# Encoder layer on 8 cores: the residual stream loaded as channels by tokens, its norm applied behind the first products, and the steps behind them in another order

## Chip, cores and metric

One Trainium2 chip; the program runs on all 8 NeuronCores, each with its own 64 of the 512 tokens, and no core speaks with another. The time is the device time in microseconds (us) of the slowest core.

## The reference, cut to what matters

```python
h = rmsnorm(x, norm_mix_g)                     # x (512, 1024): x * rsqrt(mean(x*x) + eps) * g
aq, ak, av, dq, dk, dv, dz, db, da, mq, gates = split(h @ w_in)
y_attn = windowed_gqa(rmsnorm(aq), rmsnorm(ak), av, sink, bias)      # |i-j| <= 128
q, k, v = silu(dwconv_centred(concat(dq, dk, dv), conv_w))           # 5 taps over the tokens
y_dn  = rmsnorm(gated_delta_rule(l2norm(q), l2norm(k), v, both directions)) * silu(dz)
y_mem = cross_attention(rmsnorm(mq), rmsnorm(mem) @ mem_w_kv)
x = x + (sum_b sigmoid(gate_b) * (y_b @ w_br_b)) @ w_out
x = x + (silu(a) * b) @ w_down,   [a|b] = dwconv_centred(rmsnorm(x) @ w_up)
```

## The kernel before, in words

Each core makes the output of its own 64 tokens. For the delta rule it needs keys and values of every token, so the projection to them (1024 channels) is done by every core for all tokens: 548 token columns (`XW`, with the halos of the convolution), in two banks of 274 (`BANK_W`). Everything else is done for the own tokens, or for these and their neighbours.

`walk_order()` (line 293) writes one list of steps, `ORDER`. Each of the five engines has a loop over this list and does its share of each step, in the order of the list, with semaphores between them. So what stands in the list ahead of a step also stands ahead of it in each engine's queue.

The steps at the head of the list, before:

- `("xn", t)`: one of five tiles of x (128 tokens by 1024 channels, tile `xt`). ACT squares it and sums (L1528), DVE makes the mean (L1729), ACT takes the root (L1424), DVE inverts it (L1734) and multiplies the tile by the root and by the gain `g_mix` (L1816). The gain comes by a DMA that repeats its one row over 128 partitions.
- `("x", t)`: TensorE transposes the tile (L841, permutation from `cst`), ACT rounds the result to `hT_hi` (L1538) and DVE writes what was lost into `hT_lo` (L1756).
- `("hown",)`, `("hkey",)`: POOL copies the own tokens (`ho`, `he`, L2144, L2147) and the tokens of the attention keys (`hkey_hi`, `hkey_lo`, L2159) out of them.
- `("piece", ("dn", c), ...)`, c = 0 to 7: 48 matmuls (L951: hi by hi, lo by hi, hi by lo, for 8 rows of blocks and 2 banks). A unit of weights (512 KB, tile `raw`) is rounded by ACT to `w_hi` (L1401) and DVE writes the rest to `w_lo` (L1695), in steps named by the table `SPLITS`; three units of `w_hi` exist at a time. `product_out` takes the sums out of the banks: ACT multiplies by the middle tap (the "tap", L1457, to `dnc`), DVE adds four more taps, each read from the bank (L1768), and ACT applies silu to the unit before (L1438, L1440, to `dns`).
- the memory tokens (`mem`): `("mxn", m)` is their norm (DVE L1822), `("mx", m)` their transposes, placed behind dn 2 to dn 5.
- `("bap",)`: gates of the delta rule (L914), copied out by ACT; then `("zq",)`: 8 units for z and the own queries (L881, L885) with the transposes `("nat", 0, t)` of the keys (L1223 and L841) between; then `("akv",)`, attention keys and values (L957). `("dnnorm", 0)` normalises the keys: POOL squares them (L2165), DVE sums, root, inverse (L1734), scaling by DVE (L1866) and POOL (L2170); then they are transposed again (`("kT",)`).
- `am` (attention and memory queries, L881 and L885), `mkv` (L961), and so on: from here two lists are woven, the "lane" of the delta rule's inversion steps (`levw`, `levy`, L1033, L1047; DVE's `wx` L2007, `yx` L2019) and the "fill" of products. `("anorm",)` sums squares of attention queries, keys and values on DVE (L1749, L1750) and ACT takes the root in the same step.

The matmul banks of the products are a ring of four (`G_N`), so a dn unit starts when the banks of the unit two before it are free. The weight ring has 5 places at first (`RAW_N`). SP issues every DMA, in the order of use.

## Time and profile before

| | us |
|---|---|
| median of 3 runs (468.55 to 482.79) | 469.06 |
| the profiled execution | 467.94 |
| its span, slowest core (core 4) | 466.2 |
| PE busy, share of the span | 410.3, 88% |
| DVE busy | 224.6, 48% |
| ACT busy | 143.4, 31% |
| POOL busy | 71.4, 15% |

All times of the rows further down are of core 4, in us from the start of its span. Engines: PE is TensorE's matmul, PEld its weight load, DVE VectorE, ACT ScalarE, POOL GpSimd, SP the engine that issues the DMAs. A row that merges several instructions gives their first start and the time to the last end. The bracket at a row's end is the idle time ahead of it and what ended that.

### The profile page before, as it was taken

Reading aid. Unit: us, or ns where it says so; the run is one execution under the profiler, and the core shown is the slowest. Engines: PE = TensorE matmul, PEld = TensorE weight load, DVE = VectorE, ACT = ScalarE, POOL = GpSimd, SP = SyncE. Lnnn points to the kernel's source line nnn. Section 1 sums busy time; section 2 is a strip of 40 time slices with the busy share of each in tenths; the row PEclk is TensorE's granted clock in tenths of the full one; section 3 lists DMA queues with packets and bytes.
Section 4 is the critical chain, followed back from the end, with each engine's and each line's share of the span. In section 5 each row is a group of like instructions: output and inputs, shape, how many; then the busy total and the mean of one; then the engine's idle time right before and its main releaser. Section 6 shows DMA issues by size and latency. Waiting matters only on the chain.

```text
span 466.2 us, 14734 instructions; the slowest of 8 cores (452.1 to 466.2 us)
## 1 busy us (share of the span) xinstructions
PE 410.3 (88%) x6582; PEld 267.5 (57%) x6582; DVE 224.6 (48%) x491; ACT 143.4 (31%) x314; POOL 71.4 (15%) x76
## 2 busy tenths in 40 slices
PE   1579999978798699999999889888798799999996
PEld 1479999438544477776556555547455554444531
DVE  1766896317614587853595652355413110333430
ACT  3734782336442343131232130100003122433420
POOL 0250000022510060143541144000000000000000
PEclk9999999998989799999999999999899989999999
DMA  8983212363144122239241127943699999999921
GB/s 181 328 297 103 92 54 82 128 210 116 47 158 160 48 91 92 93 92 278 102 136 49 53 88 245 373 155 94 219 315 316 355 313 332 331 342 315 380 110 24
DMA packets 23705, 85.07 MB, mean 182 GB/s; under 512 B 2627, under 2 KB 3419, under 8 KB 23515
## 3 DMA queue, kind: packets, MB, share of 16 engines
q1 hardware_dynamic: 23643, 84.14, 54.9%
q8 instruction: 52, 0.85, 0.8%
q14 instruction: 10, 0.08, 0.1%
HBM read 83.85 MB, written 0.27 MB: 180 GB/s over the span
## 4 chain that ended last, share of the span: by engine, by line
PE 73%; DVE 11%; issue 6%; DMA 5%; ACT 4%; SPq 0%; DVEq 0%; ACTq 0%
PE g_bank L881 15%; PE g_bank L951 11%; PE g_bank L885 8%; PE g_bank L961 5%; PE d_bank L1033 4%; PE d_bank L1047 4%; PE g_bank L864 4%; PE g_bank L871 3%; PE d_bank L841 3%; DMA raw<-in_stream 2%; DMA xt<-in_xs 2%; PE g_bank L873 2%; PE d_bank L849 1%; PE d_bank L1110 1%; DVE sc L1946 1%
## 5 line engine op out<-in xcount | busy, mean ns | idle before, releaser
L1047 PEld LDWEIGHTS d_bank<-wx,yx 64*64 64x64 f32 x768 | 25.5, 138 | 23.8 <-issue 22.3
L1047 PE MATMUL d_bank<-wx,yx 64*64 64x64 f32 x768 | 28.9, 225 | 9.3 <-DVE wx L2007 6.7
L1768 DVE SCALAR_TENSOR_TENSOR dnc<-g_bank,par,dnc 128x270 f32<-128x270 f32 x64 | 29.0, 494 | 14.6 <-ACT dnc L1457 13.7
L1695 DVE TENSOR_TENSOR w_lo<-raw,w_hi 128x1024 fp32r<-128x1024 f32 x18 | 23.1, 1288 | 25.8 <-ACT w_hi L1401 25.8
L881 PE MATMUL g_bank<-raw,ho 128*32 128x512 f32 x232 | 32.1, 612 | 2.1 <-DVE dnc L1768 1.1
L1033 PEld LDWEIGHTS d_bank<-yx,nn 64*64 64x64 f32 x800 | 25.4, 134 | 11.7 <-issue 9.6
L2019 DVE TENSOR_TENSOR yx<-yx,d_bank 128x512 f32<-128x512 f32 x24 | 16.5, 686 | 30.2 <-PE d_bank L1051 25.0
L1033 PE MATMUL d_bank<-yx,nn 64*64 64x64 f32 x800 | 28.7, 221 | 0.4 <-DVE yx L2019 0.2
L951 PE MATMUL g_bank<-hT_hi,w_hi 128*128 128x274 f32 x128 | 27.8, 300 | 1.3 <-DVE hT_lo L1756 1.3
L2007 DVE TENSOR_TENSOR wx<-d_bank,cst 128x512 f32<-128x512 f32 x25 | 17.2, 687 | 24.1 <-PE d_bank L1033 24.1
L2094 DVE SCALAR_TENSOR_TENSOR u_c<-d_bank,par,u_c 128x64 f32<-128x64 f32 x44 | 9.5, 277 | 39.7 <-ACT u_c L1669 39.7
L951 PE MATMUL g_bank<-hT_lo,w_hi 128*128 128x274 f32 x128 | 27.6, 297 | 0.0
L951 PE MATMUL g_bank<-hT_hi,w_lo 128*128 128x274 f32 x128 | 27.2, 295 | 0.0
L1051 PE MATMUL d_bank<-yx,wx 64*64 64x64 f32 x640 | 24.5, 226 | 1.5 <-issue 1.5
L1401 ACT CAST w_hi<-raw 128x1024 fp32r<-128x1024 f32 x18 | 18.7, 1046 | 21.9 <-DMA raw<-in_stream 11.5
L841 PE MATMUL d_bank<-cst,xt 128*128 128x128 f32 x40 | 9.8, 426 | 16.7 <-DVE xt L1816 16.7
L951 PEld LDWEIGHTS g_bank<-hT_hi,w_hi 128*128 128x128 f32 x128 | 20.9, 196 | 2.3 <-DVE hT_lo L1756 1.7
L1051 PEld LDWEIGHTS d_bank<-yx,wx 64*64 64x64 f32 x640 | 21.3, 139 | 0.1
L951 PEld LDWEIGHTS g_bank<-hT_lo,w_hi 128*128 128x128 f32 x128 | 21.1, 197 | 0.0
L951 PEld LDWEIGHTS g_bank<-hT_hi,w_lo 128*128 128x128 f32 x128 | 21.0, 195 | 0.0
L885 PE MATMUL g_bank<-raw,he 128*32 128x256 f32 x232 | 18.7, 387 | 0.0
L1669 ACT ACTIVATE u_c<-d_bank,par 128x64 f32<-128x64 f32 x44 | 14.2, 402 | 14.2 <-PE d_bank L852 14.2
(428 smaller groups left out, 838.2 us busy)
## 6 DMA issues: line engine op xcount, KB each, us to landing
raw<-in_stream SPq DMA_DIRECT2D x67, 512.0 KB, 4.5
raw_more<-in_stream SPq DMA_DIRECT2D x29, 512.0 KB, 8.7
raw_late<-in_stream SPq DMA_DIRECT2D x21, 512.0 KB, 10.0
raw_hi<-in_stream SPq DMA_DIRECT2D x18, 512.0 KB, 9.1
raw_chain<-in_stream SPq DMA_DIRECT2D x9, 512.0 KB, 8.8
xt<-in_xs SPq DMA_DIRECT2D x5, 512.0 KB, 11.0
cst<-in_consts SPq DMA_DIRECT2D x1, 1519.5 KB, 18.2
mx<-in_mem SPq DMA_DIRECT2D x1, 1024.0 KB, 7.8
```

The lines of the kernel that those rows point to most:

```text
L841: last = nc.tensor.transpose(bank[:, i * rows:(i + 1) * rows], src, perm)
L864: last = mm(bank[OWN * h + q:OWN * h + q + 32, :], act_[:, kt, q:q + 32], w[:, 512 * h:512 * h + 512], start=first, stop=final)
L881: last = mm(bank[OWN * h + q:OWN * h + q + 32, :], own[:, q:q + 32], w[:, 512 * h:512 * h + 512], start=first, stop=final)
L885: last = mm(beside[32 * j:32 * j + 32, 0:256].rearrange("p (g c) -> p g c", g=2), borders, columns[:, j // 2, j % 2], start=first, stop=final)
L951: last = mm(banks[b][:, 0:BANK_W], w[:, k, :], x_[:, kt, b * BANK_W:(b + 1) * BANK_W], start=start, stop=stop)
L961: last = mm(banks[b][:, :], x_[:, kt, b * P:(b + 1) * P], w[:, k, :], start=start, stop=stop)
L1033: last = mm(bank[half_rows[1 - g], h * CHUNK:(h + 1) * CHUNK], nn[half_rows[g], b, h, :], yx[half_rows[g], b, 1, h, :], start=True, stop=True)
L1047: last = mm(banks[0][half_rows[1 - g], cols], yx[r, b, 0, h, :], wx[r, b, h, :], start=True, stop=True)
L1051: last = mm(banks[1][r, cols], wx[r, b, h, :], yx[r, b, 0, h, :], start=True, stop=True)
L1401: copy(hi_of(u), raw_of(u)).then_inc(hi_made, 1)
L1695: v.tensor_tensor(lo_of(u), raw_of(u), hi_of(u).bitcast(F), ALU.subtract).then_inc(lo_made, 1)
L1768: ins = v.scalar_tensor_tensor(y, g_filled(fg + b)[:, j:j + n], param("conv", j * 12 + (c + 4) % 12), y, ALU.mult, ALU.add)
```

## The change

- x comes as channels by tokens: each core's 548 columns, transposed by the host, with the gain of each channel in the first 8 columns of the same array, in four loads of 590 KB (the last 491 KB). No transposes, no `g_mix`, no norm ahead of the product: `hT_hi` is x times the gain of its channel, rounded (ACT), `hT_lo` what is left (DVE). The first unit of weights is loaded ahead of x. The first product waits channel block by channel block (step `("xs", t)`).
- The norm is one factor for each token. Its squares are made by POOL, ACT and DVE (`x_sq`), summed by TensorE with a matrix of ones (`ssa`), turned so that a root can be taken (`ssb`), turned back and spread over all partitions (`ssc`, into the tile `rs`), all inside unit dn 1.
- Behind each dn product DVE multiplies the two banks by `rs` into `dnq` (tokens by `rs`, 274 columns each); this frees the banks. The taps are then 544 columns at once from `dnq`: one on ACT, four on DVE. DVE also multiplies the gates' product by `rs`; `ho` and `he` are scaled by POOL; attention keys and values are scaled as ACT copies them (`ssk`, three columns of factors).
- The steps stand in another order: `bap` ahead of dn 7, attention keys and values (`akv`) directly behind dn 7, then z and the own queries. The transposes of `mem` stand behind dn 6 and behind the second zq unit, its roots for both halves are one. The split of a weight unit stands inside DVE's work for dn 1 to dn 7. The squares of attention keys and values are steps of their own, the roots `a`, `mq`, `mk` are steps behind their sums. The weight ring has 6 places.

The core of the diff:

```diff
-CONV_W = BANK_W - 2 * HALO
-XT = 5
+CONV_W = XW - 2 * HALO
...
-RAW_N, HI_N = 5, 3
+RAW_N, HI_N = 6, 3
...
-PARTS = {"mkv": 6} | {kind: 2 for kind in OWN_KINDS}
+PARTS = {"dn": 4, "mkv": 6} | {kind: 2 for kind in OWN_KINDS}
...
-    order = [("xn", 0), ("xn", 1), ("x", 0), ("xn", 2), ("x", 1), ("xn", 3), ("x", 2), ("xn", 4), ("x", 3), ("x", 4), ("hown",), ("hkey",)]
+    one = pieces("dn", 1)
+    order = [("x0",), ("xs", 0), ("xs", 1), ("xs", 2), ("xs", 3)] + pieces("dn", 0) + [("sq", 2), ("sq", 3)]
+    order += one[:1] + [("ssa",)] + one[1:2] + [("ssb",)] + one[2:3] + [("ssc",), ("hown",), ("hkey",)] + one[3:]
+    for c in range(2, 8):
+        if c == 7:
+            order += pieces("bap")
         order += pieces("dn", c)
-        order += {0: [("bias_a",)], 2: [("mxn", 0)], 3: [("mxn", 1)], 4: [("mx", 0)], 5: [("mx", 1)]}.get(c, [])
+        order += {2: [("ssk",)], 3: [("bias_a",), ("mxn", 0)], 4: [("mxn", 1)], 5: [("mxs", 0)], 6: [("mx", 0), ("mxs", 1)]}.get(c, [])
-    order += pieces("bap") + dq[0:2] + [("baT",)] + dq[2:4] + natural[:2] + dq[4:6] + natural[2:4] + dq[6:8] + natural[4:] + dq[8:]
-    order += [("gates_s",), ("dnnorm", 0), ("edge_a",)] + pieces("akv") + [("edge_k",), ("gates_a",), ("kT",), ("edge_n",), ("dqT",)]
+    order += [("baT",)] + pieces("akv") + [("gates_s",)] + dq[0:4] + [("mx", 1)] + dq[4:6] + natural[:2] + dq[6:8] + natural[2:4] + dq[8:10] + natural[4:]
+    order += [("dnnorm", 0), ("edge_a",)] + dq[10:12] + [("gates_a",)] + dq[12:14] + [("edge_k",)] + dq[14:] + [("kT",), ("edge_n",), ("dqT",)]
...
-    fill = sum(([a, b] for a, b in zip(big, small)), []) + big[len(small):] + [("anorm",)]
+    squares_a = [("akvsq", kg) for kg in range(3)]
+    fill = sum(([a, b] for a, b in zip(big, small)), []) + sum(([a, b] for a, b in zip(big[len(small):], squares_a)), []) + big[len(small) + 3:] + [("anorm",)]
-    fill += first[0:2] + [("anorm2",)] + first[2:4] + [("mqnorm",)] + first[4:6] + [("mqnorm2",)] + first[6:]
+    fill += first[0:2] + [("root", "a")] + first[2:3] + [("anorm2",)] + first[3:4] + [("mqnorm",)] + first[4:6] + [("root", "mq")] + first[6:7] + [("mqnorm2",)] + first[7:]
...
+    for step in attention:
+        n = 2 if step[0] in ("attn_p", "attn_d") else 1
+        fill += others[:n] + [step]
+        del others[:n]
+    fill += others + [("zT",), ("edge_p",)]
...
-FIRST_SPLITS = [ORDER.index(st) for st in (("x", 3), ("x", 4), ("hkey",))]
+FIRST_SPLITS = [ORDER.index(st) for st in (("x0",), pieces("dn", 0)[-1], ("sq", 3))]
...
-            sync.dma_start(xt[:, 0, :], W["xs"][0]).then_inc(x_in[0], 16)
-            sync.dma_start(g_mix[:], W["norm_mix_g"].to_broadcast([P, D])).then_inc(gmix_in, 16)
-            for u in range(done):
+            load_unit(0)
+            for t in range(X_LOADS):
+                n = min(X_LOAD, X_COLS - X_LOAD * t)
+                sync.dma_start(xt[:, X_LOAD * t:X_LOAD * t + n], W["xs"][t, :, 0:n]).then_inc(x_in[t], 16)
+            sync.dma_start(cst[:, 0:ident], W["consts"][:, 0:ident]).then_inc(ident_in, 16)
...
-            for t in range(XT):
-                for j in range(2):
+            sync.wait_ge(part_hi, KT)
+            sync.wait_ge(x_low, KT)
...
-                pe.wait_ge(lo_made, SPLIT_NTH[u])
+                pe.wait_ge(hi_made, SPLIT_NTH[u])
+                        if k == 0 and n == 2:
+                            pe.wait_ge(lo_made, SPLIT_NTH[u])
+                        if key == ("dn", 0) and n == 0:
+                            pe.wait_ge(part_hi, kt + 1)
+                        if key == ("dn", 0) and n == 1:
+                            pe.wait_ge(x_low, kt + 1)
...
-                elif kind == "x":
-                    pe.wait_ge(x_scaled, a[0] + 1)
-                    for j in range(2):
-                        transposes(f + j, [xt[:, a[0], (4 * j + i) * P:(4 * j + i + 1) * P] for i in range(4)], const("ident"), P)
+                elif kind == "ssa":
+                    banks = [d_claim(f + b) for b in range(2)]
+                    for b in range(2):
+                        for k in range(KT):
+                            g = k % 4
+                            last = mm(banks[b][32 * g:32 * g + 32, 0:BANK_W], ones[:, 0:32], x_sq[:, k, b * BANK_W:(b + 1) * BANK_W], start=(k < 4), stop=(k >= 4))
...
+                elif kind == "ssc":
+                            if lo_ < hi_:
+                                last = mm(bank[:, lo_ - b * BANK_W:hi_ - b * BANK_W], st_x[:, t:t + 1].to_broadcast([P, P]), const("ident", cols=(lo_ - base, hi_ - base)),
...
-                fc = G_FIRST[("dn", c)]
-                for b in range(2):
-                    act.wait_ge(*g_freed(fc + b))
-                src = dnc[:, c % 3, :]
+                act.wait_ge(dn_conv, c + 1)
+                src = dnc[:, c % 2, :]
...
                     for b in range(2):
-                        bank = g_filled(fg + b)
-                        activation(dnc[:, c % 3, b * BANK_W:b * BANK_W + CONV_W], bank[:, HALO:HALO + CONV_W], ACT.Identity, scale=wcol).then_inc(tap_made, 1)
+                        act.wait_ge(*g_freed(fg + b))
+                    activation(dnc[:, c % 2, 0:CONV_W], dnq[:, HALO:HALO + CONV_W], ACT.Identity, scale=wcol).then_inc(tap_made, 1)
...
                     for b in range(3):
-                        g_done(copy(akv_n[:, b, :], g_filled(fg + b)[:, 0:2 * ATTN_KV]), fg + b)
+                        g_done(activation(akv_n[:, b, :], g_filled(fg + b)[:, 0:2 * ATTN_KV], ACT.Identity, scale=st_x[:, 14 + b:15 + b]), fg + b)
...
-                elif kind == "xn":
-                    activation(scr[:], xt[:, t, :], ACT.Square, accum_out=st_x[:, t:t + 1]).then_inc(ss_made, 1)
+                    for k in (2 * t, 2 * t + 1):
+                        activation(hT_hi[:, k, :], x_of(k), ACT.Identity, scale=xt[:, k:k + 1]).then_inc(part_hi, 1)
+                    if t == 1:
+                        activation(x_sq[:, 2:4, :], x_pair(1), ACT.Square).then_inc(x_sq_act, 1)
...
+                    for b in range(2):
+                        free(copy(rs[:, b * BANK_W:(b + 1) * BANK_W], filled(f + b)[:, 0:BANK_W]), f + b)
+                    product_out(("dn", 0))
...
-                elif kind == "anorm":
-                    root(st_a[:, 0:14])
-                elif st == ("mknorm", 1):
-                    root(st_m[:, 0:8])
-                elif kind == "mqnorm":
-                    root(st_m[:, 8:11])
+                elif kind == "root":
+                    root(*{"a": (st_a[:, 0:14], ("anorm",)), "mk": (st_m[:, 0:8], ("mknorm", 1)), "mq": (st_m[:, 8:11], ("mqnorm",))}[a[0]])
...
-                    runs = [(b, dnc[:, c % 3, b * BANK_W:b * BANK_W + CONV_W], CONV_W) for b in range(2)]
-                    dve.wait_ge(tap_made, 2 * c + 2)
+                    y = dnc[:, c % 2, 0:CONV_W]
+                    if c:
+                        dve.wait_ge(dn_conv, c)
+                    for b in range(2):
+                        cols = slice(b * BANK_W, (b + 1) * BANK_W)
+                        ins = v.tensor_tensor(dnq[:, cols], g_filled(fg + b)[:, 0:BANK_W], rs[:, cols], ALU.mult)
+                        ins.then_inc(g_free[(fg + b) % G_N], 1)
+                    if c >= 1:
+                        splits(place_)
+                    dve.wait_ge(tap_made, c + 1)
                     for j in (0, 1, 3, 4):
-                        for b, y, n in runs:
-                            ins = v.scalar_tensor_tensor(y, g_filled(fg + b)[:, j:j + n], param("conv", j * 12 + (c + 4) % 12), y, ALU.mult, ALU.add)
-                            if j == 4:
-                                ins.then_inc(g_free[(fg + b) % G_N], 1)
+                        ins = v.scalar_tensor_tensor(y, dnq[:, j:j + CONV_W], param("conv", j * 12 + (c + 4) % 12), y, ALU.mult, ALU.add)
                         if j < 4:
                             link(ins)
+                    ins.then_inc(dn_conv, 1)
...
+                        if a[0] != ("dn", 0):
+                            product_out(a[0])
+                elif kind == "xs":
+                    for k in (2 * a[0], 2 * a[0] + 1):
+                        dve.wait_ge(part_hi, k + 1)
+                        v.scalar_tensor_tensor(hT_lo[:, k, :], x_of(k), xt[:, k:k + 1], hT_hi[:, k, :].bitcast(F), ALU.mult, ALU.subtract).then_inc(x_low, 1)
+                elif kind == "mxs":
+                    m = a[0]
+                    if m == 0:
+                        by_root(st_x[:, 5:7], ("mxn", 1))
+                        dve.wait_ge(gmem_in, 16)
...
+                elif kind == "akvsq":
+                    kg = a[0]
+                    if kg == 0:
+                        link(v.memset(st_a[:], 1.0))
+                    g_evacuated(G_FIRST[("akv",)] + kg)
+                    squares(st_a[:, AH + 2 * kg:AH + 2 * kg + 2], akv_n[:, kg, 0:ATTN_KV], AD, room)
-                    link(v.memset(st_a[:], 1.0))
                     g_evacuated(G_FIRST[("am",)])
-                    for b in range(3):
-                        g_evacuated(G_FIRST[("akv",)] + b)
-                    for kg in range(3):
-                        squares(st_a[:, AH + 2 * kg:AH + 2 * kg + 2], akv_n[:, kg, 0:ATTN_KV], AD, room)
...
-                splits(place_)
+                split_inside = kind == "piece" and last_piece(st) and a[0] in [("dn", c) for c in range(1, 8)]
+                if not split_inside:
+                    splits(place_)
...
+                if st == ("xs", 0):
+                    pool.wait_ge(x_in[a[0]], 16)
+                    say(g_.tensor_tensor(x_sq[:, 2 * a[0]:2 * a[0] + 2, :], x_pair(a[0]), x_pair(a[0]), ALU.mult), x_sq_pool)
...
+                    for tile, dst, first in runs:
+                        scale = rs[:, first:first + dst.stop - dst.start].unsqueeze(1).to_broadcast([P, KT, dst.stop - dst.start])
+                        ins = g_.tensor_tensor(tile[:, :, dst], tile[:, :, dst], scale, ALU.mult)
```

VectorE around dn 3 and dn 4, before (the dn unit's eight tap instructions are `dnc`, `w_lo` is the split of a later weight unit, `hi_made` is ACT's half of it):

```order
L1768 SCALAR_TENSOR_TENSOR dnc<-g_bank,par,dnc 128x270 [waits g_full,dve_step]
L1768 SCALAR_TENSOR_TENSOR dnc<-g_bank,par,dnc 128x270 [waits g_full]
L1695 TENSOR_TENSOR w_lo<-raw,w_hi 128x1024 [waits hi_made]
L1729 TENSOR_SCALAR st_x<-st_x 128x1 [waits ss_made]
L1734 RECIPROCAL st_x<-st_x 128x1 [waits sqrt_made]
L1822 SCALAR_TENSOR_TENSOR mx<-mx,st_x,g_mem 128x1024 [waits gmem_in,dve_step]
L1768 SCALAR_TENSOR_TENSOR dnc<-g_bank,par,dnc 128x270 [waits g_full,tap_made]
```

VectorE around dn 5 and dn 6, of the change:

```order
L1837 TENSOR_TENSOR dnq<-g_bank,rs 128x274 [waits g_full,dn_conv]
L1837 TENSOR_TENSOR dnq<-g_bank,rs 128x274 [waits g_full]
L1763 TENSOR_TENSOR w_lo<-raw,w_hi 128x1024 [waits hi_made]
L1843 SCALAR_TENSOR_TENSOR dnc<-dnq,par,dnc 128x544 [waits tap_made]
L1843 SCALAR_TENSOR_TENSOR dnc<-dnq,par,dnc 128x544 [waits dve_step] x3
L1802 RECIPROCAL st_x<-st_x 128x2 [waits sqrt_made]
L1918 SCALAR_TENSOR_TENSOR mx<-mx,st_x,g_mem 128x1024 [waits gmem_in,dve_step]
L1837 TENSOR_TENSOR dnq<-g_bank,rs 128x274 [waits g_full,dn_conv]
```

The split moved from behind the taps to between the multiplication and the taps, and the scaling of `mem` moved behind the taps of dn 5.

ScalarE in one dn unit, before:

```order
L1457 ACTIVATE dnc<-g_bank,par 128x270 [waits g_full,dn_silu]
L1457 ACTIVATE dnc<-g_bank,par 128x270 [waits g_full]
L1438 ACT_TABLE_LOAD [waits g_free1]
L1438 ACTIVATE dns<-dnc 128x66 [waits g_free0]
L1440 ACTIVATE dns<-dnc 128x192
L1440 ACTIVATE dns<-dnc 128x256
L1401 CAST w_hi<-raw 128x1024 [waits g_full,raw_loaded1]
```

ScalarE in one dn unit, of the change (`g_free` is given by DVE's multiplication):

```order
L1520 ACTIVATE dnc<-dnq,par 128x544 [waits g_free1,g_free0,dn_silu]
L1501 ACTIVATE dns<-dnc 128x66 [waits dn_conv]
L1503 ACTIVATE dns<-dnc 128x192
L1503 ACTIVATE dns<-dnc 128x256
L1466 CAST w_hi<-raw 128x1024 [waits g_full,raw_loaded5]
```

The order of the row kinds is the same; what the tap waits for moved from TensorE's bank to DVE's multiplication of the same unit, and it stands ahead of the cast that DVE's split waits for.

TensorE between dn 6 and dn 7, of the change (`mx` is the first half of `mem`, `w_ba` the gates' product; before, this half stood ahead of dn 5 and the gates behind dn 7):

```order
L984 MATMUL g_bank<-hT_hi,w_lo 128x274 x2
L868 MATMUL d_bank<-cst,mx 128x128 [waits d_free3,m_scaled]
L868 MATMUL d_bank<-cst,mx 128x128 x3
L868 MATMUL d_bank<-cst,mx 128x128 [waits d_free0]
L941 MATMUL g_bank<-hT_hi,w_ba 32x274 [waits ba_in,g_free3,g_free2]
L941 MATMUL g_bank<-hT_hi,w_ba 32x274 x3
```

The transposes now stand directly behind dn 6 and wait for `m_scaled`, which DVE gives behind the taps of dn 5.

## Rows read from the trace of the kernel before

**Rows 1.** Windows: stretch, length, busy PE PEld DVE ACT POOL, granted clock, DMA, GB/s.
```profile
10.00:20.00 10.00, 5.41 (x23) 4.64 (x24) 5.98 (x13) 5.66 (x14) 2.69 (x3) 1.00 1.00 328
...
150.00:160.00 10.00, 5.89 (x139) 4.38 (x133) 6.14 (x14) 3.42 (x7) 0.00 (x0) 0.90 0.16 54
160.00:180.00 20.00, 19.81 (x297) 14.33 (x293) 16.49 (x26) 6.50 (x7) 8.24 (x7) 0.88 0.24 82
```

**Rows 2.** Timeline of the start, ACT: start, us, engine, line, what.
```profile
4.32 1.06 ACT L1528 ACTIVATE scr<-xt 128x1024 f32<-128x1024 f32 x1 [2.31 <-DMA xt<-in_xs]
```

**Rows 3.** The chain that ended last, 0 to 200 us: start, us, what.
```profile
27.82 8.09 PE g_bank L951 x48
...
69.25 12.27 PE g_bank L951 x96
...
90.69 1.02 PE d_bank L1223 x16
...
92.30 0.99 PE g_bank L881 x8
93.30 0.43 PE g_bank L885 x8
```

**Rows 4.** Timeline, POOL and DVE at one time.
```profile
16.07 1.29 POOL L2144 TENSOR_TENSOR ho<-hT_hi,hT_lo 128x512 f32<-128x512 f32 x1 [14.38 <-DVE hT_lo L1756]
...
16.45 1.99 DVE L1816 SCALAR_TENSOR_TENSOR xt<-xt,st_x,g_mix 128x1024 f32<-128x1024 f32 x1
...
27.88 4.29 POOL L2159 CAST hkey_hi<-hT_hi 128x512 fp32r<-128x512 f32 x4 [9.12 <-DVE hT_lo L1756]
27.98 3.15 DVE L1695 TENSOR_TENSOR w_lo<-raw,w_hi 128x1024 fp32r<-128x1024 f32 x2 [0.26 <-ACT w_hi L1401]
...
32.11 2.31 POOL L2159 CAST hkey_lo<-hT_lo 128x512 fp32r<-128x512 f32 x4
```

**Rows 5.** Timeline of ACT, dn 1 (table load) and dn 2.
```profile
43.90 1.28 ACT L1438 ACT_TABLE_LOAD   x1
...
49.15 0.86 ACT L1457 ACTIVATE dnc<-g_bank,par 128x270 f32<-128x270 f32 x2 [2.18 <-PE g_bank L951]
...
50.05 0.67 ACT L1440 ACTIVATE dns<-dnc 128x192 f32<-128x192 f32 x2
50.62 1.04 ACT L1401 CAST w_hi<-raw 128x1024 fp32r<-128x1024 f32 x1
```

**Rows 6.** Timeline of DVE: dn 2, scaling of `mem`, a two-bank product, an inverse.
```profile
50.05 3.73 DVE L1768 SCALAR_TENSOR_TENSOR dnc<-g_bank,par,dnc 128x270 f32<-128x270 f32 x8 [1.27 <-ACT dnc L1457]
53.69 1.22 DVE L1695 TENSOR_TENSOR w_lo<-raw,w_hi 128x1024 fp32r<-128x1024 f32 x1
...
55.44 1.28 DVE L1822 SCALAR_TENSOR_TENSOR mx<-mx,st_x,g_mem 128x1024 f32<-128x1024 f32 x1
...
112.54 0.40 DVE L1734 RECIPROCAL st_d<-st_d 128x40 f32<-128x40 f32 x1 [2.95 <-ACT st_d L1424]
...
126.00 0.76 DVE L1997 TENSOR_TENSOR nn<-d_bank,dec 128x256 f32<-128x256 f32 x2 [0.91 <-POOL dec L2207]
```

**Rows 7.** Timeline of PE: last gates row, first and last of `akv`, first of `am`.
```profile
84.69 0.65 PE L914 MATMUL g_bank<-hT_lo,w_ba 128*32 128x274 f32 x8
...
105.54 0.36 PE L957 MATMUL g_bank<-w_hi,hkey_hi 128*128 128x256 f32 x1 [3.48 <-DVE w_lo L1695]
...
115.46 0.28 PE L957 MATMUL g_bank<-w_lo,hkey_hi 128*128 128x256 f32 x1
...
122.27 1.06 PE L881 MATMUL g_bank<-raw,ho 128*32 128x512 f32 x8
```

**Rows 8.** Timeline around the sums of squares of attention: DVE and PE.
```profile
155.58 0.29 DVE L1749 TENSOR_TENSOR room<-akv_n 128x128 f32<-128x128 f32 x1
...
157.60 0.68 DVE L2007 TENSOR_TENSOR wx<-d_bank,cst 128x512 f32<-128x512 f32 x1
...
158.55 0.37 PE L1047 MATMUL d_bank<-wx,yx 64*64 64x64 f32 x2 [4.11 <-DVE wx L2007]
```

223 lines of the change are left out of this document (137 added, 86 removed).

## Prediction

> **What bounds the kernel now.** I read the windows first: TensorE is busy 5.4 of the 10 us from 10 to 20 while the DMAs move 328 GB/s [rows 1]. Then the chain that ended last. Its first product, dn 0, starts at 27.82 [rows 3]; until then x is loaded, normed and transposed. From there dn units follow each other without a gap, the last two in 12.27 us, 6.14 for 48 matmuls, to 81.5; dn 0 itself took 8.09 [rows 3], so 1.95 us were lost at the lower clock level (1.2 GHz) after the idle start. Behind the dn units come the gates (end 85.3 [rows 7]), the queries with the key transposes, then `akv`, which waited 3.48 us, and the products of `am` start at 122.27 [rows 7]. I use two marks: the end of dn 1 (27.8 + 8.1 + 0.7 for a small product between + 6.14 = 42.8) and the start of `am`. What follows `am` is bound by TensorE except for a few gaps, the clearest one 4.11 us at 158.55 [rows 8].
>
> **The start.** The first 512 KB land at 4.3 [rows 2]; now that is weight unit 0. Each x load is 590 KB, 1.8 us at 328 GB/s [rows 1]: 6.1, 7.9, 9.7, 11.2. ACT rounds a block of 548 columns in some 0.6 us, DVE needs 0.75 for the rest (1.28 for 1024 [rows 6], scaled with a fixed part). But POOL starts to square 1096 columns at 6.1, and this takes about 2.5 us (1.29 for 512 [rows 4]). The rows show DVE and POOL at one time slowed by each other: DVE's 1.28 became 1.99 beside POOL's `ho`, and two splits of 1.22 took 3.15 while four copies of POOL took 4.29, which alone take 2.31 [rows 4]. These sums fit one after the other, not both at once. So DVE's first block ends at 9.3 and TensorE's steady work on dn 0 starts there: 9.3 + 8.1 (with the lower level) - 0.5 (the hi parts went ahead) = 16.9.
>
> In dn 1, three of its four parts are 4.6; `ssa` is 16 narrow matmuls, a quarter of the 64 of the gates (3.8 from dn 7's end at 81.5 to 85.3 [rows 3, 7]), 0.9; `ssb` and `ssc` are 0.6 and 0.9 by the transposes (0.6 for four, the step from the first pair at 90.69 to the product at 92.30 being 1.6 [rows 3]). I add 0.7, as DVE's square comes late behind two splits that meet POOL, 0.5 for the last copy to `rs` and 0.8 for the first multiplication (two of 256 took 0.76 [rows 6]). That gives 16.9 + 4.6 + 0.9 + 0.6 + 0.9 + 0.7 + 0.5 + 0.8 = 25.9, so M0 = 26, where Mc is the end of the multiplication of unit c. dn 1 ends at 26.1, against 42.8: **16.7 us ahead**.
>
> **The dn units.** The order shows a closed turn from one multiplication to the next: Mc, ACT's tap, silu of the unit before, ACT's cast `w_hi`, DVE's split `w_lo`, four taps on DVE, M(c+1). Each waits for the one before it, by a semaphore or by its place in its queue. Its terms:
> - ACT from tap to the end of the cast: 49.15 to 51.66 is 2.51 with two taps of 270 [rows 5]; with one of 544, 2.3.
> - split 1.22 [rows 6].
> - four taps: before, eight in 3.73 from the banks, 0.47 each [rows 6]. One of 544 lies between 0.68 (1.28 x 544/1024) and 0.93 (two old ones). Near the 1024-column row I take 0.80 with the link, 3.2 for four.
> - multiplication 0.78 and handoffs 0.1.
>
> The sum is **7.6 us a turn** against 6.14 of TensorE. Before, this turn didn't exist: the tap read the bank as soon as TensorE was through, and the split stood behind the taps.
>
> M1 = 26.0 + 0.6 + 3.2 + 0.8 + 0.1 + 2.3 = 33.0; the 2.3 are POOL's scaling of `ho` and `he` and its eight copies, which start with `rs` and meet the taps of dn 0 (one POOL instruction of 0.6 to 0.7 before each of three or four of them). M2 = 33.0 + 7.6 + 1.3 (table load [rows 5]) = 41.9; M3 = 49.5, M4 = 57.1, M5 = 64.8. A unit starts when the multiplication two before it is done: dn 6 runs from M4 = 57.1 to 63.2. Then TensorE's queue has the transposes of `mem`, which need DVE's scaling, and this stands behind the taps of dn 5: 64.8 + 2.3 + 1.3 (table load) + 1.2 + 3.2 + 0.2 + 1.3 + 0.1 = 74.4. **TensorE idles some 11 us here**, with the gates and dn 7 queued behind the wait. Transposes 2.0 and the gates 3.8 + 0.9 (lower level again, for which I take what dn 0 lost, 1.95, as both extras together) end at 81.1, dn 7 at 87.2, M7 at 88.0. `akv` needs that bank: transposes of the gates 1.3 to 88.5, then 10.2 [rows 7] less the 1.8 that its own late start cost, 8.4, ends at 96.9; copies 0.8.
>
> **Queries to `am`.** From 97.7: five units of 1.42 (0.99 + 0.43 [rows 3]), one transposition of `mem` 0.9, the five key transposes 3.4, to 109.1. Copy, squares, sum, mean, root and inverse are 3.2 (two DVE passes of 0.69 and the inverse 0.40 [rows 6] the largest), so the inverse ends at 112.3. Before, from its end at 112.94 [rows 6] to `am` at 122.27 it took 9.3, over POOL's scaling, the transposes and the first decay matrix; nothing of that is changed. 121.6 against 122.3: **only 0.7 us is left** of 16.7. Turn and idle 10, and `akv` and the queries serial behind them, ate it.
>
> **Behind `am`.** The sums for keys and values (155.58 to 157.60, 2.0 [rows 8]) leave the queue ahead of `wx`, and the rest stands behind it: the gap of 4.11 shrinks to about 1.6, saving 2.5. The clock granted was 0.90 and 0.88 in the two windows there [rows 1], 3.4 us lost in all; a shorter gap may save 1.4 of it. The sixth ring place, 0.6. Together 4.5, bounds 0 and 8.5.
>
> **Sum.** 467.94 - 0.7 - 4.5 = 462.7. The profiled execution lies 1.1 below the median and 0.6 below the fastest run, so I keep **463 us**. Bounds: cheap taps and tap on ACT (turn 6.9) -4, no meeting of DVE and POOL -4.5, no lower level after the gap -3, behind `am` -4: 447. Dear ones (turn 8.3) +4.5, nothing behind `am` +4.5, all of POOL's copies in DVE's way +2.5: 474.
>
> A rule of the Trainium skill bears on the meeting of DVE and POOL: the page "SBUF — State Buffer", section "Who interferes with whom", says that a VectorE instruction with two SBUF inputs contends with a GpSimd instruction that reads SBUF, the later one being blocked until the first is done, while one with at most one SBUF input (outside the faster modes) doesn't. Rows 4 agree: both pairs add up as if served in turn. It speaks against this change, as the old taps read a bank and the new ones have both inputs in SBUF; by it the loss stands at my 4.5 us, and without it the sum would be 458.
>
> **Rivals.**
> 1. TensorE stays the bound: the turn is under 6.14 because the split doesn't wait for the cast or the taps are far cheaper. From M0: five units 30.7, small steps 1.3, transposes, gates, dn 7 10.7 end at 69; `akv` 78.5, keys 91, `am` at 103.5. Time 467.9 - 18.8 - 4.5 = 444.6. For it speaks only that the durations are short of proof; against it that even the cheap ends give 6.9. Chance 0.12.
> 2. The turn binds as forecast, but behind `am` the whole gap, clock and ring come back (8.5), and POOL costs half: 456. Chance 0.15.
> 3. Slower: the 1.5 us that TensorE idles in each unit hold it at the lower level. A dn unit is then about 10.9 (48 x 274 columns at 1.2 GHz), more than the turn, from dn 4 on: 41.9 + 3 x 10.9 = 74.6 for dn 6, then 2.0, 7.6 and 10.9 give M7 = 96 instead of 88, and 1.9 in `akv`: 473; if it lasts through the queries, 490. It decides when idle time of a fifth in each unit is enough. Against it: the window from 10 to 20 is busy 5.4 of 10 and the granted clock says 1.00, while 5.9 of 10 gave 0.90 [rows 1]; so the case is open. The page "TensorE: Matmul & The Clock Gate", section "What's actually happening", says that the default state is throttled and that activity releases the throttle; by that rule the time would be this rival's 473. Chance 0.13, of which 0.05 beyond 478.4.
> 4. The change doesn't start early after all, since x loads queue as before (a wide load among others). Then M0 is later one for one, still hidden by nothing: +3 puts it at 466. It lies in the forecast's range.
>
> **Numbers.** The forecast with rival 4 has 0.60. About 2% (9.4 us) is what a measurement can tell: under 459.7 lie rivals 1 and 2 and 0.12 of the forecast, 0.39; above 478.4 0.06; between, 0.55.
>
> **What would show it.** Right: dn 0 ends near 17; `rs` near 25; DVE's multiplications 7.6 apart from dn 2 on; PE idle for some 11 us ahead of the `mem` transposes; `am` at 121 to 122; PE's gap before `wx` down from 4.1 to under 2. Wrong: multiplications 6.2 apart (rival 1), dn units of 10 us (rival 3), `am` before 115 or after 127.

## The result and the profile after

| | before | after |
|---|---|---|
| median, us | 469.06 (466.94 to 482.79, 5 runs) | 480.00 (477.62 to 520.01, 5 runs) |
| the profiled execution, its span | 467.94, 466.2 | 480.0, 478.2 |
| PE busy | 410.3 | 415.0 |
| first `dec` product to the end, mean of the 8 cores | 340.0 | 343.6 |
| first `dec` product (L992, now L1022), mean of the 8 cores | 121.5 | 128.5 |

The changed kernel takes 1.024 times the time of before, with an interval of 1.019 to 1.029: it is slower, by about 2%. The forecast was 463, range 447 to 474. In some executions, whatever the kernel, cores of a die show a granted clock below 0.94 and a longer span; an execution without such cores is called clean below.

The *mean span* of a kernel is taken over all its cores at 0.94 or more, in all its timed executions: 460.0 to 461.0 for the kernel before in each session of runs, 471.8 for the changed one. Single cores scatter by about 4 around it, so a mean over 30 cores is good to about 0.8 (an estimate from that scatter).

The last two lines of the table are the split that the rest uses. They are read on each core at 0.94 or more of the profiled execution, from the timeline of TensorE: the first `dec` product (`am` starts 1.03 later), and the span less this. For core 4 before they are 121.25 and 344.9. The second is the less certain one. The run with `mem` moved (a2, below) has the steps of the changed kernel behind `am` and 340.7 there instead of 343.6, so a difference of 3 between two profiled executions proves nothing by itself. The mean span less the first `dec` product is steadier, and is called the long mean behind: 339.0 before (460.5 less 121.5) and 343.3 after.

Timeline of DVE after the change, core 6. The rows with `rs` are the multiplications M0 to M6:

```profile
28.78 0.79 DVE L1837 TENSOR_TENSOR dnq<-g_bank,rs 128x274 f32<-128x274 f32 x2 [2.75 <-ACT rs L1600]
30.48 3.96 DVE L1843 SCALAR_TENSOR_TENSOR dnc<-dnq,par,dnc 128x544 f32<-128x544 f32 x4 [0.90 <-ACT dnc L1520]
34.48 0.79 DVE L1837 TENSOR_TENSOR dnq<-g_bank,rs 128x274 f32<-128x274 f32 x2
...
43.64 0.79 DVE L1837 TENSOR_TENSOR dnq<-g_bank,rs 128x274 f32<-128x274 f32 x2
46.98 1.23 DVE L1763 TENSOR_TENSOR w_lo<-raw,w_hi 128x1024 fp32r<-128x1024 f32 x1 [2.55 <-ACT w_hi L1466]
48.13 3.24 DVE L1843 SCALAR_TENSOR_TENSOR dnc<-dnq,par,dnc 128x544 f32<-128x544 f32 x4
51.41 0.79 DVE L1837 TENSOR_TENSOR dnq<-g_bank,rs 128x274 f32<-128x274 f32 x2
...
66.92 0.79 DVE L1837 TENSOR_TENSOR dnq<-g_bank,rs 128x274 f32<-128x274 f32 x2
...
76.17 1.28 DVE L1918 SCALAR_TENSOR_TENSOR mx<-mx,st_x,g_mem 128x1024 f32<-128x1024 f32 x1
77.37 0.78 DVE L1837 TENSOR_TENSOR dnq<-g_bank,rs 128x274 f32<-128x274 f32 x2
```

From 43.64 to 51.41 are 7.77: multiplication, 2.55 idle until ACT's cast is through, split 1.23, taps 3.24. Before, the split stood behind the taps and DVE had no idle time ahead of it [rows 6]. TensorE, same core:

```profile
77.51 1.97 PE L868 MATMUL d_bank<-cst,mx 128*128 128x128 f32 x8 [11.10 <-DVE mx L1918]
...
121.67 0.39 PE L1400 MATMUL d_bank<-edge,cst 64*64 64x8 f32 x4 [5.16 <-DVE edge L2060]
121.99 1.93 PE L908 MATMUL g_bank<-raw,ho 128*32 128x512 f32 x8
123.69 1.08 PE L912 MATMUL g_bank<-raw,he 128*32 128x256 f32 x8
124.70 3.73 PE L868 MATMUL d_bank<-cst,dn_nat 128*128 128x128 f32 x20
...
129.79 1.10 PE L1022 MATMUL d_bank<-dec,cst 128*128 128x512 f32 x2 [0.85 <-POOL dec L2300]
130.82 1.06 PE L908 MATMUL g_bank<-raw,ho 128*32 128x512 f32 x8
```

`am` starts at 130.82 against 122.27 [rows 7]. The wait of 5.16 has the low clock behind it: a query unit takes 1.93 and 1.08 there against 1.06 and 0.64 at 130.82 and behind. The windows, columns as in [rows 1], say the same, a granted clock of 0.66:

```profile
70.00:80.00 10.00, 2.49 (x16) 1.90 (x20) 6.34 (x9) 3.37 (x9) 0.00 (x0) 0.50 0.00 0
80.00:90.00 10.00, 10.00 (x102) 7.05 (x95) 7.53 (x12) 1.63 (x3) 0.00 (x0) 0.84 0.01 2
...
120.00:130.00 10.00, 7.48 (x45) 5.05 (x46) 3.35 (x14) 6.03 (x16) 2.74 (x4) 0.66 0.19 68
```

Where the forecast and core 6 part:

| mark | forecast | measured | late by |
|---|---|---|---|
| end of dn 0 | 16.9 | 19.0 | 2.1 |
| M0 | 26.0 | 29.57 | 3.6 |
| M1 | 33.0 | 35.27 | 2.3 |
| M5 | 64.8 | 67.71 | 2.9 |
| M7 | 88.0 | 92.39 | 4.4 |
| inverse of `dnnorm` ends | 112.3 | 117.3 | 5.0 |
| start of `am` | 121.6 | 130.82 | 9.2 |
| `am` to the end | 339.4 | 347.4 | 8.0 |

Together 17.2. Two waits of TensorE behind `am`'s start are of another length. Ahead of `wx` the 4.11 of [rows 8] are 1.91, but ahead of the transposes of the second softmax 0.55 became 4.29. Core 6 after the change, then core 4 before:

```profile
160.22 0.27 PE L1077 MATMUL d_bank<-wx,yx 64*64 64x64 f32 x2 [1.91 <-DVE wx L2099]
289.24 1.58 PE L1333 MATMUL d_bank<-cst,sc 66*128 66x66 f32 x12 [4.29 <-DVE sc L2038]
```

```profile
272.57 0.94 PE L1268 MATMUL d_bank<-cst,sc 66*128 66x66 f32 x12 [0.55 <-DVE sc L1946]
```

### The profile page after: what moved, and what is told of

Same layout as the page of the kernel before. It is cut to its first block and busy times, and to the rows that moved or that the text cites. A ratio compares the mean times of both kernels' runs of the same rounds, so it can differ in the third digit from the quotient of the medians.

```text
span 478.2 us, 14705 instructions; the slowest of 8 cores (466.7 to 478.2 us)
## 1 busy us (share of the span) xinstructions
PE 415.0 (87%) x6606; PEld 268.1 (56%) x6606; DVE 226.5 (47%) x463; ACT 138.5 (29%) x292; POOL 78.6 (16%) x81
## 5 line engine op out<-in xcount | busy, mean ns | idle before, releaser
L908 PE MATMUL g_bank<-raw,ho 128*32 128x512 f32 x224 | 33.6, 674 | 1.1 <-ACT akv_n L1539 1.1
L1843 DVE SCALAR_TENSOR_TENSOR dnc<-dnq,par,dnc 128x544 f32<-128x544 f32 x32 | 25.8, 806 | 2.7 <-ACT dnc L1520 1.8
L1520 ACT ACTIVATE dnc<-dnq,par 128x544 f32<-128x544 f32 x8 | 6.0, 750 | 38.6 <-DVE dnq L1837 38.6
```

Of the source, the lines that this page charges most:

```text
L908: last = mm(bank[OWN * h + q:OWN * h + q + 32, :], own[:, q:q + 32], w[:, 512 * h:512 * h + 512], start=first, stop=final)
L1843: ins = v.scalar_tensor_tensor(y, dnq[:, j:j + CONV_W], param("conv", j * 12 + (c + 4) % 12), y, ALU.mult, ALU.add)
```

## The experiments

Line numbers of experiments are up to 4 above those of the changed kernel. "First dec" and "behind" are the two marks of the table above. The ratios are to the kernel before, timed in the same session. Diffs are cut to the lines that matter.

### One edit on the changed kernel

**The cast ahead of the tap** (a1). In ACT's loop the splits of a dn unit's place come before `product_out`:

```diff
+                ahead = kind == "piece" and last_piece(st) and a[0][0] == "dn" and a[0][1] >= 1
+                if ahead:
+                    splits(place_)
                 if kind == "piece":
                     if last_piece(st) and a[0] != ("dn", 0):
                         product_out(a[0])
...
-                splits(place_)
+                if not ahead:
+                    splits(place_)
```

> ACT casts w_hi of the next weight unit before the tap of the unit just done, all else as in the changed kernel (480.0). Theory A (the closed turn tap, silu, cast, split, taps, multiplication holds TensorE): the cast then ends 0.3 after the multiplication, the split 1.5 after it, taps 3.24 and multiplication 0.79 follow: 5.6, less than TensorE's 6.14. Multiplications 6.2 apart instead of 7.76, TensorE's wait ahead of the mem transposes down from 11.1 to 2.5, last multiplication of the dn units near 76 instead of 92.4, the products of am near 114.5 instead of 130.8, time near 464. Rival B (DVE itself, or the clock, sets the spacing): still 7.3 or more apart, 476 or more. Rival C (the front gets faster, but weights or vector work behind am eat it): am at 115 and time above 472.

462.47 us, ratio to before 0.990 (0.985 to 0.995), mean span 454.0. First dec 111.7, 16.8 earlier; behind 343.0. DVE, core 5:

```profile
46.20 0.79 DVE L1841 TENSOR_TENSOR dnq<-g_bank,rs 128x274 f32<-128x274 f32 x2
46.91 1.22 DVE L1767 TENSOR_TENSOR w_lo<-raw,w_hi 128x1024 fp32r<-128x1024 f32 x1
48.04 3.24 DVE L1847 SCALAR_TENSOR_TENSOR dnc<-dnq,par,dnc 128x544 f32<-128x544 f32 x4
51.31 0.79 DVE L1841 TENSOR_TENSOR dnq<-g_bank,rs 128x274 f32<-128x274 f32 x2
```

The idle 2.55 is gone. The spacing is 5.12, not the 6.2 expected: DVE was behind TensorE and caught up with it, so for some units DVE's own work shows (multiplication, split, taps), and it is shorter than my 5.6. TensorE's wait ahead of `mem` fell from 11.1 to 0.9. Theory A holds, in time too.

**Half a dose** (d4). Only the silu goes behind the cast:

```diff
                     if c:
+                        splits(place_)
                         silu_of(c - 1)
...
-                splits(place_)
+                if not (kind == "piece" and last_piece(st) and a[0][0] == "dn" and a[0][1] >= 1):
+                    splits(place_)
```

> The changed kernel (480.0) with one term taken out of the turn: ACT's silu of the unit before (0.8 with its handoff) stands behind the cast w_hi instead of ahead of it. Theory A (closed turn, the sum of its terms): 7.76 becomes 6.9 to 7.0 apart for dn 2 to dn 5, the last multiplication 4 earlier, at 88.5 on the core shown of the changed kernel, time 475 to 476.5. Rival B (the turn was bound by DVE alone and the cast-first version gained for another reason): 7.76 as before, 480. Rival C (any shortening lets TensorE bind): 6.2 and less, 470 or less.

The multiplications are 7.05 apart (49.42 to 56.47 on core 3), first dec 123.7 on four cores against 128.5. The mean span is 465.0 (12 cores) against 471.8 (34 cores). No execution was clean; their median is 483.94. The spacing came as the sum of the turn's terms had it.

**`mem` out of the way** (a2).

```diff
-        order += {2: [("ssk",)], 3: [("bias_a",), ("mxn", 0)], 4: [("mxn", 1)], 5: [("mxs", 0)], 6: [("mx", 0), ("mxs", 1)]}.get(c, [])
+        order += {2: [("ssk",)], 3: [("bias_a",), ("mxn", 0)], 4: [("mxn", 1)]}.get(c, [])
...
-    order += [("baT",)] + pieces("akv") + [("gates_s",)] + dq[0:4] + [("mx", 1)] + dq[4:6] + ...
+    order += [("baT",), ("mxs", 0), ("mxs", 1)] + pieces("akv") + [("gates_s",)] + dq[0:2] + [("mx", 0)] + dq[2:4] + [("mx", 1)] + dq[4:6] + ...
```

> The scaling of mem stands behind baT and its transposes among the queries, instead of between dn 5 and dn 7. Theory A: the multiplication of dn 6 comes at 67.7 + 7.8 = 75.5 instead of 78.2, dn 7 runs 75.6 to 81.8 (its bank waits for that multiplication), the last multiplication at 83.5 instead of 92.4; the transposes cost their 2 later, so am starts near 124 instead of 130.8 and the time is near 473.5. Rival B (those 11 us were wait that only moves, because the queries wait for the key norm anyway): am at 129 or later, 478 to 480.

474.24 us, ratio 1.015 (1.010 to 1.020), mean span 466.4, first dec 124.7. A holds: the 11 us held up dn 7 and all behind it, and that cost 4 to 6 us (3.8 by the first dec, 5.4 by the mean span).

**`akv` back as cover** (a3). The queries first, then `dnnorm`, `edge_a`, `akv`, `edge_k`:

```diff
-    order += [("baT",)] + pieces("akv") + [("gates_s",)] + dq[0:4] + ...
+    order += [("baT",)] + dq[0:4] + ...
...
-    order += [("dnnorm", 0), ("edge_a",)] + dq[10:12] + [("gates_a",)] + dq[12:14] + [("edge_k",)] + dq[14:] + [("kT",), ("edge_n",), ("dqT",)]
+    order += dq[10:] + [("gates_s",), ("dnnorm", 0), ("edge_a",)] + pieces("akv") + [("edge_k",), ("gates_a",), ("kT",), ("edge_n",), ("dqT",)]
```

> akv stands behind the queries, between the norm of the keys and edge_k, as in the kernel before; the rest as changed. Theory A (akv was the cover under which the keys were normed, and put ahead it leaves TensorE 5.2 us idle, with the half clock behind): the wait ahead of edge_k falls from 5.2 to under 2, kT transposes take 2.4 instead of 3.7, am starts near 126 instead of 130.8, time near 476. Rival B (the order of akv is indifferent; only the late start counts): am stays at 130, time 479 to 481.

First dec 123.4 and the wait ahead of `edge_k` 1.25, as by A, but the time was 481.43: in all four executions all eight cores had a mean granted clock of 0.90 to 0.92, and core 0 had 0.76 from 120 to 160 and 0.81 from 160 to 240 in the profiled one. Whether the order brings that clock is asked again below, with the cast moved.

**Everything behind `am` as before** (a4): `akvsq` directly ahead of `anorm`, each root directly behind its sums, one product unit beside each attention step.

> Behind am everything stands as before: sums of the attention keys directly ahead of anorm, each root directly behind its sums, one product unit beside each attention step. The front is as changed. Theory A (the pairing cost what the roots gained): wait ahead of wx up from 1.9 to 4.1, wait for the softmax scaling down from 4.3 to 0.6, from am to the end 347.4 becomes 346, time 478 to 480. Rival B (the forecast's 4.5 us behind am were there, hidden by something else): time 484. Rival C (the attention pairing is what made it slower): time 475 or less.

The mean span is 473.1 (17 cores) against 471.8; no execution was clean, and their median is 495.47. The wait for the second softmax stayed at 3.3. This pointed to A. The later runs show another cause: the steps did not stand as before here, since the planner's weights had moved them.

### On top of the cast ahead of the tap

**`edge_k` behind the last query unit** (c1), `dq[12:14] + dq[14:] + [("edge_k",), ("kT",)`:

> On top of a1_cast_first (462.5, am at 114.3): edge_k stands behind the last query unit instead of ahead of it. Theory A (the step my forecast missed: one query unit now stands between edge_k and the kT transposes, and runs there at half clock, 1.93 + 1.08): the unit runs under the wait, which falls from 5.15 to 3.5, am comes at 111.5, time 459.5 to 460.5. Rival B (POOL's scaling of the keys is what the kT transposes wait for, so the place of edge_k is indifferent): am at 114, 462.5.

First dec 110.1 on six cores (A: 110.5; from 111.7), the wait 3.9. The mean span fell from 454.0 to 452.2; its one clean execution took 458.05.

**`akv` as cover, again** (c2):

> On top of a1_cast_first: akv behind the queries, between the norm of the keys and edge_k, as in the kernel before. Theory A (akv is the cover for the norm of the keys): wait ahead of edge_k under 1.5, kT transposes 2.4 at full clock instead of 3.7, am at 108 to 110 instead of 114.3, time 457 to 459. Rival B (as in a3_akv_late the granted clock stays at 0.8 for a long stretch on all cores, so that order itself brings the lower clock): am at 109 to 111, but 465 or more. Rival C (akv's place is indifferent): am at 114, 462.

First dec 107.2. The wait is 2.45, and the kT transposes run at full clock, core 1:

```profile
103.91 0.28 PE L1400 MATMUL d_bank<-edge,cst 64*64 64x8 f32 x4 [2.45 <-DVE edge L2064]
104.12 2.35 PE L868 MATMUL d_bank<-cst,dn_nat 128*128 128x128 f32 x20
```

Its one clean execution took 458.34; the mean span is 450.1 (20 cores). The clock of the profiled execution is 0.96 to 0.98, so the order alone doesn't bring the low one. What brought it in a3 stays open.

**The softmax scaling as one instruction** (c3):

```diff
-                    for i in range(4):
-                        ins = v.tensor_scalar(sc[:, i, :], sc[:, i, :], st_s[0:T, 4, i:i + 1], None, ALU.mult)
-                    ins.then_inc(attn_scaled, 1)
+                    v.tensor_tensor(sc[:], sc[:], wide(st_s[0:T, 4, :], KEYS), ALU.mult).then_inc(attn_scaled, 1)
```

The rows that led there, DVE before, then DVE and POOL after, all of core 4:

```profile
271.24 1.28 DVE L1946 TENSOR_SCALAR sc<-sc,st_s 66x322 f32<-66x322 f32 x4
```

```profile
280.84 4.26 DVE L2038 TENSOR_SCALAR sc<-sc,st_s 66x322 f32<-66x322 f32 x4
```

```profile
280.74 1.27 POOL L2322 TENSOR_TENSOR nm<-nn,cst 128x512 f32<-128x512 f32 x1 [1.77 <-DVE nn L2089]
282.10 1.04 POOL L2328 TENSOR_TENSOR dec<-dn_nat,e_in 128x512 f32<-128x512 f32 x1
283.09 1.12 POOL L2329 TENSOR_TENSOR dec<-dn_nat,e_in 128x512 f32<-128x512 f32 x1
284.30 1.28 POOL L2335 TENSOR_TENSOR nm<-cst,e_gl 128x256 f32<-128x256 f32 x2
```

> On top of a1_cast_first: the softmax scaling of one group of heads is one VectorE instruction with a broadcast factor (1288 columns) instead of four of 322. The trace shows the four at 1.28 together without POOL beside them, and at 4.26 where POOL scales at the same time. Theory A (each of the four waits for one POOL instruction of 1.04 to 1.28): one instruction waits once, 1.3 + 1.5 = 2.8, TensorE's wait falls from 4.27 to about 2.8, time 461. Rival B (DVE and POOL share the port by bytes, so the whole costs the same in any form): 4.2 or more for the one instruction, time 462.5. Rival C (the wait is for something else, the exponentials of ACT or the order): the instruction short, TensorE's wait still 4.

The one instruction took 2.54 beside POOL and 1.50 alone, TensorE's wait fell to 2.56: A for the mechanism, though the edit changes the kind of the instruction together with its number, and no run parts the two. The time didn't follow: mean span 455.1 (28 cores) against 454.0. The Trainium skill, "SBUF — State Buffer", "Who interferes with whom", says that `tensor_scalar` can enter a mode, where its operands allow it, that takes the ports it shares with GpSimd, and that the instruction issued later is then blocked whole. The rows fit this, without showing the mode: the four short ones took 1.07 each on the mean, about as long as one POOL instruction beside them (1.04 to 1.27), against 0.32 before.

**Both, `akv` as cover and the one instruction** (c5):

> c2_cast_akv and c3_cast_scale together. Theory A: the two gains add up, 5 + 1.5 below a1_cast_first, 455.5 to 458. Rival: a gain in front is given back behind am (weights later than the vector work, or the clock), 460 or more.

454.63 and 456.52 in its clean executions, ratio 0.968 (0.953 to 0.983), mean span 449.7; first dec 107.3, behind 343.3. So the front of the change, mended, gives 14 us (121.5 to 107.3). This is the best version so far, and the next runs start from it.

**The first x load ahead of weight unit 0** (d1), on top of c5:

> On top of c5_cast_akv_scale: the first x load goes ahead of weight unit 0 in SP's queue. In the trace the first load lands at 4.6 to 5.6 and the second only 2.6 to 3.4 later. Theory A (TensorE's start waits for both of them and then 1.1 for the low part of x): its first product stays at 10, but without the second wait, first multiplication 1.0 to 1.5 earlier than 29.0 (mean of the cores), am at 107, time 454. Rival B (the copies and the square in front of the root chain set the multiplication, not the loads): first multiplication at 29 as before, same time.

The first multiplication starts at 28.4 on the mean against 29.0, with the cores spread from 27.4 to 30.3; first dec 107.2, mean span 449.0, its one clean execution 456.89. Less than A expected, and inconclusive at that size.

### What costs time behind `am`

The ring with five places (`RAW_N` 5) on the best version, c5 (d2), and with six on the kernel before (f1):

> On top of c5_cast_akv_scale (454.6 to 456.5): five places in the weight ring as in the kernel before, instead of six. Theory A (the sixth place is worth the 0.6 of the forecast): 455 to 457.5. Rival B (it holds nothing back, or takes bandwidth from what is needed first): same time or up to 2 faster, with am at the same 108.3 mean.

> The kernel before with six places in the weight ring instead of five, nothing else. From the first decay matrix to the end the mean of the cores is 340.0 in the kernel before. Theory A (the sixth place loads weights earlier than they are needed and lengthens what is behind am): 343, time 468 to 471. Rival B (the forecast: it is worth 0.6 by itself, and the wait of akv for its weights, 3.48, goes): 340 or less, time 463 to 467.

On the best version: 457.81, mean span 449.0; first dec 108.8, behind 340.0. On the kernel before: 464.93 against 466.74, ratio 0.994 (0.991 to 0.997), mean span 457.6 against 460.5, first dec 118.6 instead of 121.5, behind 339.5. So there the sixth place is worth 3 ahead of `am` (the forecast had 0.6 for it), where `akv` no longer waits for its weights, and costs nothing behind. On the best version it gives 1.5 ahead of `am`. Behind, the long mean is 340.2 with five places and 342.4 with six. The same on the changed kernel (f2):

> The changed kernel (480.0; 343.6 from the first decay matrix to the end) with five places. Theory A (the sixth place costs 3 behind am and gives 1.5 ahead): 340 to 341 behind, 1.5 later ahead, time 477 to 479. Rival B: 343 to 344 behind, time 480 to 482.

Behind 342.6 on six cores of the profile (343.6 with six places), first dec 129.1, mean span 471.6 (18 cores) against 471.8; no execution was clean, and their median is 490.65. The long mean behind is 342.5, among those with six places. So on the changed kernel the ring is not it, and what the sixth place costs behind `am` on the best version, if anything, stays open.

**The back part undone on the best version** (d3), and halves of it with five places (f3, f4):

> On top of c5_cast_akv_scale: everything behind am as in the kernel before (sums directly ahead of anorm, roots directly behind their sums, one product unit beside each attention step). If the forecast's 4.5 us behind am were real and only hidden: from am to the end 342.3 (mean of the cores) becomes 346.8, time 459 to 461. Rival B (worth nothing, as a4_late_back hints on its undisturbed cores, 342 against 342.5): 342, time 455 to 457, the gap ahead of wx back at 4.0 and the time it saves lost elsewhere. Rival C (it costs): under 454.

> On top of d2_best_ring5 (455.5 to 458.8, 340.0 behind): one product unit beside each attention step instead of two beside attn_d and attn_p; sums and roots stay as in the change. Theory A (the gain of the back part is in sums and roots): as d2_best_ring5 within 1. Rival B (it is in the pairing): 344, time 459 to 461.

> On top of d2_best_ring5: sums directly ahead of anorm and roots directly behind their sums, as in the kernel before; the pairing stays as in the change. Theory A (the gain of the back part is here): TensorE's wait ahead of wx back from 1.9 to 4.0, 343 behind, time 458 to 460. Rival B (in the pairing): as d2_best_ring5 within 1.

| | time | mean span | behind |
|---|---|---|---|
| c5, six places, back part of the change | 454.6 to 456.5 | 449.7 | 343.3 |
| d3, six places, back part as before | 460.89 | 453.8 | 346.5 |
| d2, five places, back part of the change | 457.81 | 449.0 | 340.0 |
| f3, five places, pairing as before | 460.03 | 451.6 | 343.3 |
| f4, five places, sums and roots as before | 461.81 | 453.4 | 344.7 |

Undoing the back part, or a half of it, costs 2 to 4 us here. But d3 has sums, roots and pairing as before and takes 346.5 behind, where the kernel before takes 340.0. Its list of steps shows what is left: the planner, which deals the fill's units out between the lane's steps by their weights, gives each of the six new steps (`akvsq`, `root`) 0.4, and so `levw`, `levy` and `dec` stand elsewhere among the products.

The new steps at no weight, with the old back part of d3 (g1) and with the back part of the change, on c5 (g2):

```diff
-    return WEIGHTS.get(st[0], 0.4)
+    return 0.0 if st[0] in ("akvsq", "root") else WEIGHTS.get(st[0], 0.4)
```

> On top of d3_best_back (460.9; 346.5 from the first decay matrix to the end): the six new steps (three sums, three roots) weigh 0 in the planner that deals product units out between the recurrence's steps, instead of 0.4 each. The order of every other step behind am is then word for word that of the kernel before. Theory A (by their weight the new steps moved every lane step against the product units, and that, not their work, costs 6 behind am): 340 to 341, as before, time 454 to 456. Rival B (the stretch behind am is longer because it starts earlier or with other queues, whatever its order): 345 to 347, 459 to 461.

> On top of c5_cast_akv_scale (454.6 to 456.5 in its undisturbed runs; 343.3): the six new steps weigh 0 in the planner, the back part as in the change. Theory A (the shift by weights costs here too, and the gain of sums, roots and pairing stays): 338 to 340, time 450 to 453. Rival B (the shift is harmless with the pairing of the change): 343, 454.5 to 457.

| mean of the cores | first dec | to the first softmax transposes | to those of the second group | to the state products (L1157, before L1127) | to the end |
|---|---|---|---|---|---|
| before | 121.5 | 124.8 | 25.7 | 55.9 | 133.7 |
| after | 128.5 | 127.3 | 30.2 | 52.0 | 134.0 |
| d3, back part as before | 107.4 | 136.0 | 23.1 | 54.2 | 133.3 |
| g1, the same with weights 0 | 107.5 | 124.6 | 24.9 | 55.8 | 133.4 |

g1 takes **453.58 us**, ratio 0.964 (0.960 to 0.969), mean span 446.5, behind 338.8: A, and the fastest of all. Its list of steps behind `am` is that of the kernel before, but for the six new ones in it. g2 took 457.7 to 460.1 in its clean executions, mean span 452.3 (78 cores), behind 346.4: A is wrong there, and it came out worse than rival B.

The long means behind say the same over many executions. They are 339.0 for the kernel before, for f1 and for g1. They are 341.3 to 343.5 for the nine versions with the back part of the change, its weights and six places (the changed kernel, a1, a2, d4, c1, c2, c3, c5, d1). They are 346.4 for d3 and 345.2 for g2.

So with the old back part the weights cost 7 us (453.8 to 446.5), and with the back part of the change they save 2.6 (452.3 against 449.7). Sums, roots and pairing of the change are no gain as such; they are one only against the shift that their own weights bring.

The difference lies ahead of the state products; from there to the end all have 133.3 to 134.2. It shows as idle time of TensorE (the stretch less PE's busy time) and as a lower clock:

| mean of the cores, first dec to the state products | us | TensorE idle | granted clock |
|---|---|---|---|
| before | 206.4 | 18.2 | 0.976 |
| after | 209.5 | 21.0 | 0.968 |
| d3 | 213.2 | 22.3 | 0.959 |
| g1 | 205.4 | 18.1 | 0.978 |
| g2 | 212.2 | 20.7 | 0.950 |
| a2, steps here as after | 206.8 | 18.7 | 0.970 |

Each row is of one execution, so the small differences in it are not to be read; a2 shows how far two executions with the same steps part.

The gap ahead of `wx`, on which the forecast rested its gain, doesn't decide it. In g1, the fastest, it is back at its old length, core 4:

```profile
142.03 0.27 PE L1077 MATMUL d_bank<-wx,yx 64*64 64x64 f32 x2 [4.13 <-DVE wx L2101]
```

## Why the prediction was wrong

**The closed turn** was right: 7.6 forecast, 7.76 measured, and its terms add up (7.05 without the silu). TensorE's 11 us ahead of `mem` came as forecast (11.1). Rivals 1 and 3 fall: the multiplications of dn 2 to dn 5 were not 6.2 apart, and the granted clock was 1.00 from 40 to 60, in the middle of the turns. Rival 2 falls too, as the stretch behind `am` grew. Rival 4 had M0 late by 3, as it came; the x loads, its reason, are 2.1 of it, the rest is below.

**The start**, 3.6 late at M0. "Each x load is 590 KB, 1.8 us at 328 GB/s" took a rate of a later window; on core 6 the DMAs moved 171 GB/s from 5 to 7 us and 323 from 7 to 9. The rows of ACT on core 6 show the first load used at 8.69 (forecast 6.1) and the second at 10.88 (7.9):

```profile
5.09 1.04 ACT L1466 CAST w_hi<-raw 128x1024 fp32r<-128x1024 f32 x1 [2.85 <-DMA raw<-in_stream]
8.69 1.39 ACT L1587 ACTIVATE hT_hi<-xt 128x548 fp32r<-128x548 f32 x2 [2.56 <-DMA xt<-in_xs]
10.88 1.40 ACT L1587 ACTIVATE hT_hi<-xt 128x548 fp32r<-128x548 f32 x2 [0.80 <-DMA xt<-in_xs]
```

That is 2.1 at the end of dn 0. The small products in dn 1 were mis-sized, 0.9, 0.6 and 0.9 forecast:

```profile
20.57 2.06 PE L1214 MATMUL d_bank<-x_sq,ones 128*32 128x274 f32 x32
...
24.20 1.17 PE L1222 MATMUL d_bank<-ones,ss_part 128*128 128x1 f32 x10
...
26.84 1.43 PE L1232 MATMUL d_bank<-cst,st_x 128*128 128x128 f32 x12
```

They are 4.66 instead of 2.4. The first has 32 matmuls in the trace, half of the gates' 64 and not a quarter: I had set the 16 of the code against the 64 of a trace that counts each of them twice. POOL in the way of the taps of dn 0 cost 0.7 (3.96 against 3.24), not 2.3, which gave 1.3 back by M1.

**Between M5 and M7** 1.5 more. 1.0 of it is the gates, 5.7 instead of 4.7, by the low clock behind the 11 us (0.50 and 0.84 in two windows), which I had put at less; the rest is small steps of 0.4 and less.

**"nothing of that is changed"** is the step that failed ahead of `am`. From the inverse of `dnnorm` to `am` I took the 9.3 of before. It took 13.5. A query unit, `dq[14:]`, had been moved between `edge_k` and the kT transposes (2.7 to the next row), and it and the transposes ran at the lower clock behind a wait of 5.16 that the forecast didn't have (3.73 against 2.36 before). That wait is there because `akv` no longer stands over the key norm. c1 shows the first, 1.6 of it; c2 shows both, 4.5.

**Behind `am`** the forecast was -4.5, and +3.6 came on the mean of the cores (8.0 between forecast and core 6). The gap ahead of `wx` shrank as forecast, 4.11 to 1.9. What failed is the silent step under it, that all other steps stay where they were and that a shorter gap is a shorter kernel. The edit of the back part moved the whole weave, by its own order and by the weights of its six new steps, and every version with that weave is 2.3 to 4.5 us slower there. With every old step behind `am` back in its old place the loss is gone (g1: 338.8 in the profile, a long mean of 339.0 as before).

Which of the moved steps costs it isn't shown. The weights alone are not it: taken out under the back part of the change they leave it slower (g2). Nor is it the softmax scaling that the new weave put beside POOL's, 4.26 for 1.28: mending it gave nothing that the mean spans show (455.1 against 454.0; 449.7 against 450.1). Nor is it the ring (f2).
